# Scores of the first two query groups as pairs of 64-row matmuls, a last root on ScalarE, and a new order of work

**Profiler page.** The page is one execution under the profiler, slowest core; times in us unless marked ns, Lnnn a source line. Parts: engine busy times, 40 slices in busy tenths (PEclk is TensorE's granted clock), DMA queues, the critical chain, the costliest instruction groups (busy, mean ns, idle before and its releaser), DMA issues.

```text
span 769.4 us, 15590 instructions; the slowest of 8 cores (767.4 to 769.4 us)
## 1 busy us (share of the span) xinstructions
PE 749.1 (97%) x4738; PEld 378.0 (49%) x4738; DVE 463.7 (60%) x692; ACT 384.4 (50%) x616; POOL 334.1 (43%) x439
## 2 busy tenths in 40 slices
PE   7899999999999999999999999999999999999995
PEld 6646545565555555444444444444444444444443
DVE  3786685762544765688887770522877777762222
ACT  4648647476889899545454440211444454531111
POOL 1377663433567871677654551100344433330000
PEclk9899999999999999999999999999999999999998
DMA  8996488273699775688897674442544443002221
GB/s 265 319 268 169 105 205 191 54 97 53 151 156 205 185 171 124 122 146 165 182 191 124 110 122 72 135 140 109 121 72 83 82 75 63 1 0 83 110 82 55
DMA packets 63072, 99.25 MB, mean 129 GB/s; under 512 B 35856, under 2 KB 41872, under 8 KB 61968
## 3 DMA queue, kind: packets, MB, share of 16 engines
q1 hardware_dynamic: 50304, 65.88, 31.6%
q0 software_dynamic: 12688, 32.38, 25.9%
HBM read 100.60 MB, written 16.78 MB: 153 GB/s over the span
## 4 chain that ended last, share of the span: by engine, by line
PE 91%; issue 2%; DMA 2%; POOL 2%; DVE 1%; ACT 1%; SPq 0%; DVEq 0%; POOLq 0%; ACTq 0%
PE ps L1338 39%; PE ps L1352 20%; PE ps L1289 7%; PE ps L1222 7%; PE ps L1324 6%; PE ps L1210 6%; PE ps L1302 4%; DMA MEM<-w_vu 2%; POOL MEM L673 1%; POOL MEM L667 0%; PE ps L1270 0%; ACT MEM L894 0%; SPq L530 0%; POOL MEM L730 0%; PE ps L1197 0%
## 5 line engine op out<-in xcount | busy, mean ns | idle before, releaser
L1338 PE MATMUL ps<-MEM 128*128 128x512 bf16 x1408 | 310.4, 379 | 0.4 <-issue 0.4
L942 DVE SCALAR_TENSOR_TENSOR MEM<-ps,MEM 128x1023 f32<-128x1023 f32 (+1 forms) x176 | 225.0, 1281 | 76.2 <-ACT MEM L920 68.5
L673 POOL TENSOR_TENSOR MEM<-MEM 128x1024 bf16<-128x1024 f32 (+4 forms) x97 | 192.6, 1992 | 148.8 <-DVE MEM L1124 77.6
L1338 PEld LDWEIGHTS ps<-MEM 128*128 128x128 bf16 x1408 | 137.1, 98 | 162.2 <-issue 0.8
L920 ACT ACTIVATE MEM<-ps,MEM 128x1024 f32<-128x1024 f32 x88 | 106.0, 1205 | 149.2 <-PE ps L1338 147.9
L894 ACT ACTIVATE MEM<-ps 128x512 bf16<-128x512 f32 (+1 forms) x320 | 150.4, 544 | 45.4 <-PE ps L1289 30.5
L1352 PE MATMUL ps<-MEM 128*128 128x512 bf16 (+2 forms) x726 | 152.3, 373 | 0.0
L1352 PEld LDWEIGHTS ps<-MEM 128*128 128x128 bf16 x726 | 70.1, 98 | 82.2
L833 ACT ACTIVATE MEM<-ps 128x1024 f32<-128x1024 f32 (+3 forms) x34 | 33.2, 977 | 140.0 <-PE ps L1352 122.2
L1289 PE MATMUL ps<-MEM 72*128 72x512 bf16 (+1 forms) x320 | 99.8, 347 | 0.6 <-issue 0.2
L663 POOL TENSOR_SCALAR MEM<-MEM 128x1 f32<-128x1 f32 x63 | 16.3, 258 | 167.5 <-ACT MEM L833 159.4
(11 more groups left out here) (83 smaller groups left out, 474.0 us busy)
## 6 DMA issues: line engine op xcount, KB each, us to landing
MEM<-w_up_r POOLq DMA_DIRECT2D x44, 512.0 KB, 6.8
MEM<-x SPq DMA_DIRECT2D x32, 512.0 KB, 5.7
x1s<-MEM SPq DMA_DIRECT2D x16, 512.0 KB, 5.6
MEM<-x1s SPq DMA_DIRECT2D x16, 512.0 KB, 4.5
out<-MEM SPq DMA_DIRECT2D x15, 512.0 KB, 2.6
MEM<-w_down POOLq DMA_DIRECT2D x22, 256.0 KB, 8.5
MEM<-w_qk SPq DMA_DIRECT2D x4, 1024.0 KB, 21.3
MEM<-MEM SPq DMA_DIRECT2D x24, 128.0 KB, 3.7
```

Of the source, the lines that this page charges most:

```text
L673: return pool.tensor_tensor(out=out, in0=a, in1=b, op=op)
L942: return dve.scalar_tensor_tensor(out=out, in0=src, scalar=weight, in1=acc, op0=ALU.mult, op1=ALU.add)
L1338: ins = pe.matmul(bk[b + tb], lhsT=wu[n % 6][:, c, half * 128:(half + 1) * 128], rhs=HY[:, c, g * 1024 + tb * 512:g * 1024 + tb * 512 + 51 ...
```

**Old kernel.**

| | us |
|---|---|
| time, median of 3 runs | 778.33 (772.88 to 823.08) |
| the profiled execution's own time | 771.02 |
| its span, on its slowest core | 769.4 |
| TensorE matmuls busy | 749.1 (97%) |
| VectorE busy | 463.7 (60%) |
| ScalarE busy | 384.4 (50%) |
| GpSimd busy | 334.1 (43%) |
| matmuls' share of the chain that ended last | 91% |

**Computes.**

```python
h = rmsnorm(x, norm_mix_pre)
q, k, v, u = split(h @ w_in)              # 8 heads x 64 each; u: 512 channels
q, k = rope(q), rope(k)
# each query: its own block of 256 keys (causal) and its 3 best past blocks,
# ranked by q . mean(k over the block)
gate = where(past, q . k_mean, -inf);  sel = top_k(gate, 3)
y_attn = softmax(q . k[sel + own] / 8) @ v[sel + own]
y_pool = (trailing means of u over 2/4/8/16, minus u) @ w_pool ...
x = x + rmsnorm([y_attn, y_pool] @ w_out, norm_mix_post)
h = rmsnorm(x, norm_ffn_pre)
f = (silu(conv3(h @ w_up)[gate]) * conv3(h @ w_up)[value]) @ w_down
x = x + rmsnorm(f, norm_ffn_post)
```

**Patch.** The moves of groups 0 and 1 are made twice, so that queries and keys of a head lie on rows 0 to 63 and on rows 64 to 127. Their scores contract over 64 rows, even key tiles on the lower rows and odd ones on the upper, and stand in the list as pairs. The rows of the mask for the keys of groups 0 and 1, which groups 2 and 3 still need, are loaded over the second copy once group 1 has read it (`jb`). The zeros are gone. The identity is made on GpSimd, and five small loads have become one. The root of the last tile is taken on ScalarE, refined by a Newton step on VectorE. All five lists are new; parts of the output and up-projections need not run in their number's order any more, and one `p` is often cut by other matmuls. More warm-up matmuls stand at the start.

```diff
-        W62@0 T0@1 W15@0 T1@2 W2@0 V0:0-4@3 W1@0 V0:4-6 W6@0 V1:0-2@4 V0:6 V1:2-5 V0:7 V1:5-8 W2@0 T2@0 V0:8-11 V1:8-11
...
-        s59@0 U5:0-2@6 gate2:2 s60@1 s61@2 s62@0 U5:2-4 gate2:3-16 p56@3 s63@1 p57 s64@2 U5:4 p58 s65@0 p59 p60 p61 p62
...
+        W61@0 T0:0-3@1 W5@0 T0:3-6 W1@0 T0:6 W7@0 T0:7 W11@0 V0:0-3@2 W1@0 V0:3-8 W20@0 T1:0-2@3 W1@0 T1:2-4 W1@0 T1:4
+        W1@0 T1:5-8 W11@0 T2:0-2@4 W1@0 T2:2-4 W1@0 T2:4 W1@0 T2:5-8 V1:0-4@5 T3:0-2@6 V1:4 T3:2 V1:5 T3:3 V1:6 T3:4-6
...
+        gT2:1-4 U8:6-8 P1.0:3 U9:0@6 p56:0@3 U9:1 s62@1 s63@0 p56:1 U9:2 p56:2 U9:3 p56:3 p57:1-3 U9:4 p57:3 U9:5 p58:2
+        p80:1 Q14.0:4-8 p80:2 s86@2 s87@0 p80:3 p81:1 P2.0:0@5 p81:2 P2.0:1 p81:3 P2.0:2 p82:2 P2.0:3 p82:3 p83 P2.0:4
...
-        x0 cst x1 gcol w0 x2 x3 w1 x4 x5 x6 x7 w2 rope0 cols w3 rope1 tab w4 w5 w6 w7 x8 x9 pc rope2 x10 x11 mv4.0 mv4.1
...
+        x0 tab w0 x1 x2 x3 w1 x4 x5 x6 x7 w2 rope0 w3 rope1 w4 w5 w6 w7 x8 x9 pc rope2 x11 x10 mv4.0 xt8 mv4.1 xt9 y0.0
...
-        moved = ring("moved", units, [u % 3 if u > 3 else 3 + u % 3 for u in units], 32)
+        copies = lambda u: 2 if u < 8 else 1
+        moves = [(u, s, d) for u in units for s in range(2) for d in range(copies(u))]
+        move_in = ring("moved", moves, [u % 3 if u > 3 else 3 + u % 3 for u, s, d in moves])
+        moved = {u: move_in[(u, 1, copies(u) - 1)] for u in units}
...
                     dst = QT[G % 2] if u % 2 else KT[G]
-                    sp.dma_start(out=dst[32 * s:32 * s + 32, 4 * hg:4 * hg + 4, :], in_=stg[u % 3][s]).then_inc(moved.sem(u), 16)
+                    for d in range(copies(u)):
+                        r0 = 64 * d + 32 * s
+                        sp.dma_start(out=dst[r0:r0 + 32, 4 * hg:4 * hg + 4, :], in_=stg[u % 3][s]).then_inc(move_in.sem((u, s, d)), 16)
...
+                elif name == "id":
+                    pool.memset(ident, 1.0).then_inc(ident_set.sem, 1)
+                    pool.wait_ge(*ident_set[0])
+                    pool.affine_select(out=ident, in_=ident, pattern=[[-1, 128]], compare_op=ALU.is_equal, fill=0.0, base=0,
+                                       channel_multiplier=1).then_inc(ident_set.sem, 1)
...
-                elif name == "zq":
-                    for c in range(8):
-                        pool.wait_ge(*cast[(1, c)])
-                    pool.wait_ge(*rooted[NP - 1])
-                    pool.memset(MEM[64:72, aQT + 2048:aQT + 4096], 0.0).then_inc(zeros_set[1].sem, 1)
-                    pool.wait_ge(*zeros_set[1][1])
...
+                elif name == "jb":
+                    pool.wait_ge(*scored(1, range(4 * k, 4 * k + 4)))
+                    for g in range(2):
+                        cast_in(KT[g][64:72, 4 * k:4 * k + 4, :], blk_d[:, g * 512:(g + 1) * 512].unsqueeze(1).to_broadcast([8, 4, 512]), blk01_in.sem(k))
...
-            pool.wait_ge(*tail_mean[2])
-            pool.tensor_tensor(out=rs[1][:, 0:1], in0=rv[1][:, 2:3], in1=mhalf, op=ALU.pow).then_inc(tail_root.sem, 1)
...
+            act.activation(out=sm[:, 145:146], in_=rs[0][:, 0:1], func=AF.Sqrt)
             act.wait_ge(*d_out[NT - 2])
             for i, (a, n) in enumerate(SQW):
                 act.wait_ge(*full[(("D", NT - 1, 0), ("D", NT - 1, 1), ("tail",))[i]])
                 square(n1b[0][:, a:a + n], (bk[t], bk[t + 1], bk[b2])[i][:, 0:n], sq[1][:, i:i + 1], tail_sq.sem)
+            act.wait_ge(*tail_sq[2])
+            act.wait_ge(*tail_mean[1])
+            act.activation(out=rs[1][:, 0:1], in_=sq[1][:, 2:3], func=AF.Sqrt, scale=1.0 / D, bias=rv[1][:, 1:2]).then_inc(tail_root.sem, 1)
...
-                dve.tensor_tensor(out=n1[:, a:a + n], in0=(bk[t], bk[t + 1], bk[b2])[i][:, 0:n], in1=g_fpost[:, a:a + n],
-                                  op=ALU.mult).then_inc(tail_n1.sem, 1)
+                dve.scalar_tensor_tensor(out=n1[:, a:a + n], in0=(bk[t], bk[t + 1], bk[b2])[i][:, 0:n], scalar=-0.5,
+                                         in1=g_fpost[:, a:a + n], op0=ALU.mult, op1=ALU.mult).then_inc(tail_n1.sem, 1)
             dve.wait_ge(*tail_root[0])
+            dve.wait_ge(*tail_mean[2])
+            dve.reciprocal(out=y0, in_=root).then_inc(tail_newton.sem, 1)
+            dve.wait_ge(*tail_newton[0])
+            dve.scalar_tensor_tensor(out=vyy, in0=y0, scalar=y0, in1=rv[1][:, 2:3], op0=ALU.mult, op1=ALU.mult).then_inc(tail_newton.sem, 1)
+            dve.wait_ge(*tail_newton[1])
+            dve.scalar_tensor_tensor(out=y1, in0=vyy, scalar=3.0, in1=y0, op0=ALU.subtract, op1=ALU.mult).then_inc(tail_newton.sem, 1)
+            dve.wait_ge(*tail_newton[2])
             dve.wait_ge(*tail_n1[2])
             dve.wait_ge(*x_in[("xd", NT - 1)])
             for hf in range(2):
                 cs = slice(hf * 512, hf * 512 + 512)
-                dve.scalar_tensor_tensor(out=xs[3][:, cs], in0=n1[:, cs], scalar=rs[1][:, 0:1], in1=xs[3][:, cs],
+                dve.scalar_tensor_tensor(out=xs[3][:, cs], in0=n1[:, cs], scalar=y1, in1=xs[3][:, cs],
...
-                        if kt // 4 == g and first("blk", g):
+                        if kt // 4 == g > 1 and first("blk", g):
                             pe.wait_ge(*blk_in[g])
+                    if G > 1 and kt < 8 and first("blk01", hg):
+                        pe.wait_ge(*blk01_in[hg])
                     if first("Q", G, hg):
                         pe.wait_ge(*moved[4 * G + 2 * hg + 1])
-                    if first("mask", G):
-                        pe.wait_ge(*(zeros_set[G][G] if G < 2 else mask_in[G]))
-                    pe.matmul(bk[b][:, c0:512], lhsT=KT[kt // 4][0:72, h, (kt % 4) * 128:(kt % 4) * 128 + 128], rhs=QT[G % 2][0:72, h, c0:512],
+                    if G > 1 and first("mask", G):
+                        pe.wait_ge(*mask_in[G])
+
+                    rw = slice(0, 72) if G > 1 else slice(64 * (kt % 2), 64 * (kt % 2) + 64)
+                    pe.matmul(bk[b][:, c0:512], lhsT=KT[kt // 4][rw, h, (kt % 4) * 128:(kt % 4) * 128 + 128], rhs=QT[G % 2][rw, h, c0:512],
                                     start=True, stop=True).then_inc(full[u][0], 1)
...
-    idtri = np.zeros((128, 2, 128), f)
-    idtri[:, 0, :] = np.eye(128)
-    idtri[:, 1, :] = np.where(tp > t, 0.0, 3e38)
+    tab = np.concatenate([mk.reshape(128, 192), gcol, colp, hm], axis=1)
```

More of the change, by code:

```diff
@@ L47 @@
[L47 to L51, removed]
@@ L396, in build @@
         pbs = sm[:, 148:152]
-        aMK = carve(192)
+        aMK = carve(212)
+        tables = f32v(aMK, 212)
         mk = f32v(aMK, 192).rearrange("p (a q j) -> p a q j", a=3, q=8)
-        colp = f32v(carve(8), 8)
-        hm = f32v(carve(4), 4)
+        gcol, colp, hm = f32v(aMK + 192, 8), f32v(aMK + 200, 8), f32v(aMK + 208, 4)
         ksum = f32v(carve(4), 4).rearrange("p (s j) -> p s j", s=2)
@@ L441, in build @@
         done = {b: [] for b in range(8)}
-        for name, key, lo, hi, _ in LIST["pe"]:
+        for at, (name, key, lo, hi, _) in enumerate(LIST["pe"]):
             b = BANK.get(unit(name, key))
@@ L445, in build @@
                 done[b] += [("D", NT - 1, 0), ("D", NT - 1, 1)] if lo == 0 else []
-            elif name not in ("W", "p") and hi == length(name, key):
+            elif name not in ("W", "p") and (LAST[(name,) + key] == at if name in ("O", "F") else hi == length(name, key)):
                 done[b].append((name,) + key)
@@ L495, in build @@
         o_sq, o_x1_sq = sig("o_sq", keys("act", "os")), split("o_x1_sq_", "xsq")
-        o_rv, o_rs, o_x1, o_rv2, o_rs2 = (sig("o_" + n, keys("pool", k)) for n, k in (
-            ("rv", "ov"), ("rs", "or"), ("x1", "oa"), ("rv2", "xv"), ("rs2", "xr")))
+        o_x1 = sig("o_x1", [k[0] for n, k, lo, hi, _ in LIST["pool"] if n == "oa" and k[1]])
+        o_rv, o_rs, o_rv2, o_rs2 = (sig("o_" + n, keys("pool", k)) for n, k in (
+            ("rv", "ov"), ("rs", "or"), ("rv2", "xv"), ("rs2", "xr")))
         o_xn = sig("o_xn", keys("dve", "ox"))
@@ L509, in build @@
         last_out = ring("last_out", range(2), range(2))
-        tail_sq, tail_mean, tail_n1, tail_root, tail_out = (sig("tail_" + n, range(k)) for n, k in (
-            ("sq", 3), ("mean", 3), ("n1", 3), ("root", 1), ("out", 2)))
+        tail_sq, tail_mean, tail_n1, tail_root, tail_newton, tail_out = (sig("tail_" + n, range(k)) for n, k in (
+            ("sq", 3), ("mean", 3), ("n1", 3), ("root", 1), ("newton", 3), ("out", 2)))
         block = st.enter_context(nc.Block())
@@ L518, in projected @@
         def projected(G):
-            return last_full([(k, t) for k in "VU" for t in range(4 * G, 4 * G + 4)] + [("Q", 4 * G + j, 1) for j in range(4)])
+            return last_full([(k, t) for k in "VU" for t in range(4 * G, 4 * G + 4)] + [("Q", 4 * G + j, s) for j in range(4) for s in range(2)])
         scored = lambda G, hs: last_full([("s", STEP[(G, h, kt)]) for h in hs for kt in range(4 * G + 4)])
@@ L551, in _ @@
                         load(xt(k), xrow(k), x_in.sem(("x", k)))
[L552 to L558 removed]
                 elif name == "tab":
[L560 removed]
```

(17 more changed lines are left out.)

417 lines of the change are left out of this document (231 added, 186 removed).

**Outcome.** The kernel now needs 1.7% more time.

| | before | after |
|---|---|---|
| time, median (lowest to highest), us | 775.61 (772.43 to 823.08) | 785.44 (784.77 to 786.11) |
| the profiled execution's own time, us | 771.02 | 785.35 |
| its span on the slowest core, us | 769.4 | 783.7 |
| spans of all cores, us | 767.4 to 769.4 | 777.3 to 783.7 |
| from the last matmul to the end of the span, us (cores 5 and 0) | 8.7 | 6.2 |

The ratio of the times is 1.0167, with a 95% interval of 1.015 to 1.0184: the kernel became slower, by about 13 us (0.0167 of 772). The highest time before belongs to an execution that the ratio leaves out. The page of the kernel after, on its slowest core, core 0: span, busy time, the chain of work that ended last, and the groups of TensorE where the change acts.

A forecast was written before the change was run, and what follows sets the result against it. TensorE was taken as the bound, busy for 749.1 of 769.4 us. Pairs 6, start 3 and tail 0.2 made about 9 us off executions of 771.0 to 778.3: 765 us forecast, range 756 to 775.

The forecast's parts named there:

- 6 for the pairs: Scores of groups 0 and 1: each pair costs its wider member, saving 6.9 us, counted as 6 after switches and late partners.
- 3 for the start: From 10 to 40 us: added warm-up matmuls may keep TensorE's clock up, counted as 3 us.
- 0.2 for the tail: At the end: a root on ScalarE and three small VectorE steps win 0.2 us at most.
- the moves made twice: Doubled moves of groups 0 and 1: off the path if they land in time, no cost counted.
- the new order in the middle: The changed order of work in the middle of the kernel: counted as nothing.
- within 2%: Whole kernel: chance 0.73 of a time within 2% of before; faster by more 0.2, slower by more 0.07.
- a sign of this: From 230 to 260 us: 29.56 of 30 us on TensorE, 27.39 on ScalarE, read as slack on the next engine.
- something kept back for switches: Scores of groups 0 and 1: full-to-half array switches and late partners keep some of 6.9 us, leaving 6.
- an overlap that fails: Strongest way to slower: halves don't overlap, switches drain 0.17 us twice for 48 pairs, 16 us, some 784; no own chance.
- the late block tables: Block tables loaded later: off the path if they land in time, no cost counted.

**Why the prediction was wrong.**

Forecast were 765 us (756 to 775), 9 us faster: 6 for the pairs, 3 for the start, 0.2 for the tail, nothing for the moves made twice, and the new order in the middle "counted as nothing". Measured were 785.44 us, 13 us slower. The ratio, 1.0167, lies in the band "within 2%" that was given 0.73, but on the other side of 1 than the forecast, so that this is luck.

**The step that failed is the new order counted as nothing; it is the main cause.** With scores at full height and everything else of the change, the kernel takes 785.2 us in the new lists and 770.5 in the old ones: the lists alone cost 14.7 us. The traces show how. TensorE was busy for 93.74 of the 96.2 us from the first score to the first score of group 2, so that work which is put there makes it longer; the new lists put 9.7 us of other columns there (U10, U11, U15, parts of U13 and U14, P2, and some that stood ahead of the first score), and with the pairs it takes 12.5 us more. At full height it takes 12.3 us more in the new lists than in the old ones, compared on one core of each: 9.1 us of columns and 3.2 us of waits.

From group 2 to the last value matmul 7.7 us of that work are missing, and the stretch takes 145.1 us instead of 145.7. There TensorE now loses 5.8 us ahead of scores, which wait for exponentials, in place of 2.4, and 5.7 us ahead of output projections, which wait for their banks, in place of 2.4 (time from one matmul's start to the next, less the columns of the first). With the wait for the root behind the output projection taken out, the stretch takes 144.4 us; with the exponentials of groups 2 and 3 shortened to 384 of 512 columns, 143.0 to 143.5; neither shows beyond its interval in the time (ratios 1.0166 and 1.0153 for 1.0167). With both cuts the kernel takes 781.5 us and the stretch 141.9, 3.1 us less. Not all of that is due to the new lists, since in the old ones each cut alone takes 0.9 us off the stretch. What holds the rest at these two places is open, and lists that leave only the moved work where it was were not run.

The forecast had a sign of this: 29.56 of 30 us on TensorE beside 27.39 on ScalarE between 230 and 260 us say that ScalarE is free for 2.6 us of 30 there, so TensorE can give up little before it waits for ScalarE. A list that is new from end to end is a term of the sum. It can be sized from the diff by counting the columns that change stage: here the added ones were paid in full where TensorE had no slack, and of the 7.7 us that were removed 0.6 us came back where it stood close to another engine's pace.

Some 10 us of the difference show on cores that kept the full clock from the first to the last matmul (767.6, 767.9 and 768.1 us on three cores before, 777.3, 778.2 and 779.2 on three after). The slowest core after takes 6.4 us more than the fastest: its first score comes 1.9 us later, and its two stretches behind it take 2.7 and 1.8 us more. Each of these holds 3.4 us at half clock (1.2 GHz), which cost 1.7 us each as an estimate (half of 3.4). Five cores after fall to half clock for 3.4 or 6.8 us after the first score, no core before; with full-height scores none of the eight does with the old lists, but six of the eight with the new ones. On the four cores that fell at 77 to 80 us TensorE had waited 2.7, 4.0, 3.4 and 2.4 us for a transposed tile of x before it. So the half clock goes with the lists for the most part; with scores on halves in the old lists one core of eight had such a stretch.

**The pairs were right in mechanism, wrong in size and sign.** The forecast was that a pair costs its wider member, which with something kept back for switches made 6 us. The halves overlap: the second member starts 3 to 4 ns after the first. But each passage from the full array to halves costs about 0.1 us, and each passage back as much. The forecast set the drain against an overlap that fails, as one rival; in fact both hold, the overlap and a loss at each switch. By medians over 16 pairs each, a pair of 512 and 512 columns takes 0.421 us against 0.435 at full height in the same lists, 512 and 384 take 0.417 against 0.383, 256 and 128 take 0.311 against 0.167: 16 x (-0.014 + 0.034 + 0.144) = 2.6 us more, instead of 6 less. At that price a pair of even the widest scores saves next to nothing. Where the new lists wait anyway, undoing the pairs returned none of it (785.2 us); in the old lists, where TensorE is the limit, scores on halves cost 9.1 us, in 74 stretches, 58 of them a lone score that pays both passages (0.417 us for 0.219 with 512 columns). The Trainium skill, page "TensorEngine Tiling (Array Packing)", section Key Properties, says that a change of the tiling mode, not just of the tile, drains the TensorE; the trace agrees in that time is lost at each change, 0.1 us each way, though it does not tell emptying the array from loading the weights, which start only then. The Trainium skill, page "TensorE: Matmul & The Clock Gate", Part 3, section The mechanism, gives the span of packed matmuls as one duration and about 4 ns for each further one; the 4 ns are seen here, but the passages in and out are not in that span and are half of the 0.417 us of a pair of 512 and 384 columns.

**The start gave nothing on the path, where 3 us were forecast.** The warm-ups did keep the clock: 1.00 from 20 to 40 us on the slowest core, 0.85 before. But the first score came at 59.9 to 62.4 us on the eight cores, as before (60.0 to 62.3), with less of Q5 and U0 done by then and 4.5 us more of warm-up columns. The 3 us were read from the slowest core alone, which had 6.8 us of half clock; three cores of the same run had none there and reached the first score at 60.1, 60.2 and 60.8 us. So a full clock could win 2 us at most, on the slowest core.

**The tail was mis-sized.** A root on ScalarE was to win 0.2 us; from the last sum to the last scaling it lost 0.3 (1.82 against 1.51 us). Yet the stretch from the last matmul to the end fell from 8.7 to 6.2 us (on the slowest core of each): GpSimd's closing drain had started with the root at 761.9 us and lasted 7.3, and the program ended with it, 3 us after the last store had landed; with the root on ScalarE the drain is over before the store. The root alone, put into the kernel before, brought 1.7 us (770.5 us).

**The moves made twice and the late block tables** were taken as free, and are: with them, the old lists and full-height scores the kernel takes 770.5 us, as much as the kernel before with the new root alone.

The range (756 to 775) missed by 10 us because its slow side held only the pairs: the strongest way to slower that was named, halves that don't overlap, would have given 784 us; that this is near the measured time is chance, since the trace contradicts its reason.

**What to carry to other kernels.**

When the order of work is new, count by stage which columns come and which go, before anything else: work that left a stretch where a second engine is close to full bought 0.6 us of 7.7 here, and it cost its whole length where TensorE had no slack. A pair of half-array matmuls between full-array ones has to save more than the two passages cost, 0.2 us here; gather many of them in one stretch or leave them. Read what ended the program on the last core from its last records, too: the last store need not be it.

**What the runs showed of the hardware that was not expected.**

- Passing between the full array and two halves costs about 0.1 us each way at full clock (medians 0.099 and 0.106 us over 48 pairs), though the halves themselves run at the same time (starts 3 to 4 ns apart). A lone score on half the array pays it as well: 0.417 us for 0.219 with 512 columns. In all 96 scores on halves on core 0 the weight load starts 4 to 31 ns ahead of its matmul; at full height it started some 0.2 us ahead, while the matmul before it ran (85.328 us for a score at 85.543).
- GpSimd closes its list with a drain of 7.3 to 8.1 us. It starts with the last operation in GpSimd's list, so one small operation there, late in the kernel, can set the end: the span behind the last matmul fell from 8.7 to 6.2 us without it, and the time by 1.7 us when the root was moved alone.
- Four cores that waited 2.4 to 4.0 us for a transfer at some 75 us ran the next 3.4 to 6.8 us at 1.2 GHz, so that a wait cost more than its own length.
